# GpSimd instead of VectorE makes the low parts of the 14 row tiles

## The diff under test

The subtraction that makes the low part of a row tile moves from VectorE's program to GpSimd's, with the same operands and the same semaphores. There it stands behind the two powers of the tile and in front of the load of the next rows. The 14 items rows_i leave VectorE's order; the other orders are only broken into lines anew.

```diff
--- before.py
+++ after.py
@@ ORDER["dve"]: rows_0 to rows_13 are gone, nothing else is changed @@
-        sine Kb_0 rope_sq0 w_4 rope_sq1 w_5 gate_w rows_0 pre_0 Kb_1 rows_1 glo_0 w_6 cum_0 rope_sk pre_1 low
...
+        cols_1 wkl2 wkl3 sine Kb_0 rope_sq0 w_4 rope_sq1 w_5 gate_w pre_0 Kb_1 glo_0 w_6 cum_0 rope_sk pre_1
@@ -573,6 +575,9 @@
                 pool.wait_ge(sem("x_eps"), i + 1)
                 pool.tensor_tensor(rstd[:, u:u + 1], eps[:, u:u + 1], nhalf[:], ALU.pow).then_inc(sem("x_rstd"), 1)
                 pool.tensor_tensor(rstd2[:, u:u + 1], eps[:, u:u + 1], none[:], ALU.pow).then_inc(sem("x_rstd2"), 1)
+                pool.wait_ge(sem("xr_hi"), i + 1)
+                pool.tensor_tensor(xr[u][2][:], xr[u][0][:], xr[u][1][:].bitcast(F32), ALU.subtract
+                                   ).then_inc(sem("xr_lo"), 1)
                 if 2 <= i + 1 < NT:
                     load_rows(i + 1)
 
@@ -1324,10 +1329,6 @@
                         dve.wait_ge(sem("xc_hi"), i + 2)
                         dve.tensor_tensor(xc[u][2][:], xc[u][0][:], xc[u][1][:].bitcast(F32), ALU.subtract
                                           ).then_inc(sem("xc_lo"), 1)
-                elif name == "rows":
-                    dve.wait_ge(sem("xr_hi"), i + 1)
-                    dve.tensor_tensor(xr[u][2][:], xr[u][0][:], xr[u][1][:].bitcast(F32), ALU.subtract
-                                      ).then_inc(sem("xr_lo"), 1)
                 elif name == "Kb":
```

More of the change, by code:

```diff
@@ L129 @@
     "sp": """
-        params pos consts own0 own1 own2 own3 w_0 wkl0 w2 w_1 cols0b cols0a w_2 wlow w_3 wkl1 rows0 wkl2 cols1
-        wkl3 rows1 masks w_4 w_5 w_6 window w_7
+        params pos consts own0 own1 own2 own3 w_0 wkl0 w2 w_1 cols0b cols0a w_2 wlow w_3 wkl1 rows0 wkl2
+        cols1 wkl3 rows1 masks w_4 w_5 w_6 window w_7
     """.split(),
@@ L136 @@
     "pe": """
[L137 to L146, removed]
@@ L147 @@
-        KXd_12 span8 KXa_13 KXc_13 KXb_13 KXd_13 pv2 vC S0 S1 intra0 gla0 intra1 gla1 osum0 osum1 win0 win1
-        spread0 win2 spread1 win3 part0 part1
+        posb rstd sk sv sq0 sq1 Ka_0 Kb_0 rope_sq0 Ka_1 rope_sq1 rcol lowT_0 Kb_1 pre_0 sq2 sq3 rope_sk
+        lowT_1 cum_0 low pre_1 KXc_0 KXb_0 KXa_0 KXd_0 k0 rope_sq3 cum_1 Ka_2 score1_0 Kb_2 KXa_1 KXc_1
+        KXb_1 svT0 lowT_2 KXd_1 pre_2 k1 q1 cum_2 Ka_3 Kb_3 KXc_2 rope_sq2 lowT_3 KXb_2 KXa_2 KXd_2
+        pre_3 q0 score0 cum_3 Ka_4 Kb_4 score1_1 lowT_4 KXa_3 pre_4 KXb_3 KXc_3 KXd_3 r1 Ka_5 Kb_5 cum_4
@@ new lines @@
+        r0 svT2 lowT_5 KXc_4 pre_5 KXa_4 gk KXb_4 KXd_4 Ka_6 cum_5 Kb_6 r2 KXb_5 KXa_5 KXc_5 KXd_5 svT1
+        lowT_6 r3 pre_6 Ka_7 v1 Kb_7 cum_6 v0 lowT_7 KXb_6 KXc_6 pre_7 KXa_6 KXd_6 v2 cum_7 v3 Ka_8 Kb_8
+        KXc_7 turn11 KXb_7 KXa_7 lowT_8 KXd_7 pre_8 Ka_9 span0 cum_8 Kb_9 vB turn0 KXc_8 KXa_8 lowT_9
+        KXb_8 KXd_8 pre_9 turn10 Ka_10 Kb_10 cum_9 pv1 vA KXc_9 KXa_9 lowT_10 KXb_9 KXd_9 pre_10
+        score2_0 Ka_11 score2_1 Kb_11 pv0 cum_10 lowT_11 pre_11 span1 KXc_10 KXa_10 KXb_10 KXd_10 span2
@@ L149 @@
+        cum_11 Ka_12 Kb_12 span3 KXc_11 KXb_11 KXa_11 KXd_11 lowT_12 turn20 pre_12 span4 Ka_13 span5
+        cum_12 Kb_13 turn21 lowT_13 KXb_12 pre_13 KXc_12 span6 KXa_12 span7 cum_13 KXd_12 span8 KXa_13
+        KXc_13 KXb_13 KXd_13 pv2 vC S0 S1 intra0 gla0 intra1 gla1 osum0 osum1 win0 win1 spread0 win2
+        spread1 win3 part0 part1
     """.split(),
     "act": """
-        square0 h0 h1 square1 h2 square2 square3 w_0 wkl0 h3 w_1 cols_0 rstd w_2 w_3 sk wkl1 w2 rows_0 wkl2
-        cols_1 wkl3 sq0 sine sq1 Kb_0 w_4 gate_w lowT_0 rcol w_5 rows_1 Kb_1 pre_0 w_6 ghi_0 sq2 sq3 lowT_1
@@ L153 @@
[L153 to L161, removed]
+        square0 h0 h1 square1 h2 square2 square3 w_0 wkl0 h3 w_1 cols_0 rstd w_2 w_3 sk wkl1 w2 rows_0
+        wkl2 cols_1 wkl3 sq0 sine sq1 Kb_0 w_4 gate_w lowT_0 rcol w_5 rows_1 Kb_1 pre_0 w_6 ghi_0 sq2
@@ new lines @@
+        sq3 lowT_1 cum_0 pre_1 w_7 ghi_1 cols_2 w_8 lowb cum_1 rows_2 cols_3 Kb_2 svT0 lowT_2 w_9 pre_2
+        ghi_2 w_10 cum_2 rows_3 Kb_3 cols_4 lowT_3 w_11 pre_3 ghi_3 cum_3 rows_4 Kb_4 cols_5 lowT_4
+        pre_4 w_12 w_13 exp0 ghi_4 rows_5 cum_4 Kb_5 cols_6 svT2 lowT_5 pre_5 ghi_5 gk cum_5 exp1 rows_6
+        Kb_6 cols_7 lowT_6 w_14 w_15 svT1 w_16 pre_6 ghi_6 rows_7 Kb_7 cum_6 w_17 lowT_7 v1 pre_7 v0
+        ghi_7 cols_8 cum_7 v2 rows_8 v3 diff levels0 cols_9 Kb_8 turn11 lowT_8 pre_8 ghi_8 cum_8 rows_9
@@ L162 @@
+        turn0 Kb_9 cols_10 vB lowT_9 levels1 pre_9 ghi_9 turn10 levels2 cum_9 rows_10 Kb_10 vA cols_11
+        pv1 lowT_10 pre_10 ghi_10 rows_11 pv0 Kb_11 cum_10 lowT_11 cols_12 pre_11 ghi_11 exp2 cum_11
+        rows_12 Kb_12 levels3 cols_13 lowT_12 turn20 pre_12 ghi_12 rows_13 cum_12 Kb_13 lowT_13 turn21
+        pre_13 ghi_13 w_18 cum_13 sums pv2 vC w_19 silu w_20 S0 S1 w_21 osq0 mix osq1 orst0 orst1 w_22
+        mixhi0 mixhi1 w_23
     """.split(),
     "dve": """
-        pos posb h_lo0 h_lo1 w_0 h_lo2 rstd h_lo3 w_1 wkl0 cols_0 w_2 newton sv wkl1 w_3 tables cols_1 wkl2 wkl3
@@ L165 @@
-        sine Kb_0 rope_sq0 w_4 rope_sq1 w_5 gate_w rows_0 pre_0 Kb_1 rows_1 glo_0 w_6 cum_0 rope_sk pre_1 low
[L166 to L173, removed]
+        pos posb h_lo0 h_lo1 w_0 h_lo2 rstd h_lo3 w_1 wkl0 cols_0 w_2 newton sv wkl1 w_3 tables cols_1
@@ new lines @@
+        wkl2 wkl3 sine Kb_0 rope_sq0 w_4 rope_sq1 w_5 gate_w pre_0 Kb_1 glo_0 w_6 cum_0 rope_sk pre_1
+        low w_7 glo_1 cols_2 k0 rope_sq3 w_8 cum_1 score1_0 Kb_2 w_9 cols_3 pre_2 lowb glo_2 w_10 k1
+        cum_2 q1 Kb_3 cols_4 rope_sq2 pre_3 q_first glo_3 q0 score0 cum_3 w_11 Kb_4 score1_1 pre_4
+        cols_5 glo_4 r1 w_12 w_13 cum_4 Kb_5 cols_6 r0 pre_5 glo_5 gk cum_5 r2 Kb_6 cols_7 w_14 w_15
+        norm0 r3 pre_6 glo_6 norm1 w_16 cum_6 Kb_7 pre_7 w_17 glo_7 cols_8 cum_7 levels0 mult Kb_8
@@ L174 @@
+        cols_9 times0 pre_8 glo_8 span0 cum_8 levels1 Kb_9 levels2 cols_10 pre_9 glo_9 cum_9 times1
+        Kb_10 levels3 cols_11 pre_10 score2_0 glo_10 score2_1 Kb_11 cum_10 times2 pre_11 span1 glo_11
+        cols_12 span2 cum_11 norm2 span3 Kb_12 cols_13 times3 pre_12 span4 glo_12 span5 cum_12 Kb_13
+        pre_13 span6 glo_13 span7 cum_13 span8 w_18 sums w_19 w_20 w_21 mix oms0 oms1 ogate0 onewt0
         ogate1 onewt1 omix0 omix1 omixlo0 w_22 w_23 omixlo1
```

## The computation

```python
# x (1, 2048, 1024) f32; one layer
h = rms_norm(x, norm1_w)
z = h @ w_in                     # GLA q,k,v,r,low-rank gate; sliding-window q,k,v
o_gla = gla_mixer(...)           # 4 heads, chunked gated linear attention:
#   gk = log_sigmoid(low @ w2 + b) / 16,  b = cumsum(gk)
#   state = exp(b_last) * state + (k * exp(b_last - b))^T v     over all earlier rows
o_swa = swa_sink_mixer(...)      # window 128, partial rotary, sinks
x = x + concat(o_gla, o_swa) @ w_out
x = x + conv_ffn(rms_norm(x, norm2_w), ...)     # D_FF 2816, causal conv of width 3
out = rms_norm(x, final_norm_w)
```

## Where the time went without the edit

| what | value |
| --- | --- |
| time, median of 3 (lowest, highest) | 447.07 us (447.02, 490.61) |
| profiled execution: its time, the span of its slowest core | 444.29 us, 442.4 us |
| spans of the 8 cores in it | 438.1 to 442.4 us |
| granted TensorE clock, mean of each core | 0.986 to 0.997 |
| busy: PE, PEld, DVE, ACT, POOL | 427.9 (97%), 394.6 (89%), 345.7 (78%), 278.6 (63%), 46.2 us (10%) |
| chain that ended last, by engine | PE 83%, ACT 6%, DMA 5%, issue 2%, DVE 2%, POOL 1% |

### Its profile

How to read it: one execution, slowest core, us unless ns; L and a number is a source line. 1 busy time by engine, 2 the same in 40 slices (tenths; PEclk the granted TensorE clock), 3 DMA queues, 4 the chain that set the end, 5 groups by cost and what they waited for, 6 DMA issues and landing times.

```text
span 442.4 us, 8306 instructions; the slowest of 8 cores (438.1 to 442.4 us)
## 1 busy us (share of the span) xinstructions
PE 427.9 (97%) x3160; PEld 394.6 (89%) x3160; DVE 345.7 (78%) x636; ACT 278.6 (63%) x504; POOL 46.2 (10%) x82
## 2 busy tenths in 40 slices
PE   7999999999999998999999999999999999999995
PEld 4799899899999877887799999999999999999993
DVE  3998877876969896977577789787787888778784
ACT  5788656668847868665837656554555555555543
POOL 0012132222212222210003000000000000000001
PEclk9999999999999998999999999999999999999998
DMA  7995343636431320311965545555555555555102
GB/s 201 311 321 179 102 143 119 192 116 214 147 97 59 124 105 7 138 49 51 277 245 184 176 166 185 170 186 180 186 191 190 188 179 181 178 183 189 49 0 96
DMA packets 19973, 69.16 MB, mean 156 GB/s; under 512 B 2219, under 2 KB 2654, under 8 KB 19934
## 3 DMA queue, kind: packets, MB, share of 16 engines
q1 hardware_dynamic: 16190, 55.29, 38.4%
q0 software_dynamic: 3600, 13.11, 8.9%
q10 hardware_dynamic: 144, 0.23, 0.1%
HBM read 67.57 MB, written 1.05 MB: 155 GB/s over the span
## 4 chain that ended last, share of the span: by engine, by line
PE 83%; ACT 6%; DMA 5%; issue 2%; DVE 2%; POOL 1%; SPq 0%; POOLq 0%; DVEq 0%; ACTq 0%
PE kx_ps L594 9%; PE own_ps L594 8%; PE kx_ps L596 8%; PE kx_ps L595 8%; PE own_ps L596 8%; PE own_ps L595 8%; PE r_ps L594 4%; PE r_ps L596 4%; PE r_ps L595 4%; PE a_ps L594 4%; PE a_ps L595 4%; PE a_ps L596 4%; DMA x_rows_raw<-in_x_rows 2%; PE own_ps L749 2%; DMA w_raw<-in_stream 1%
## 5 line engine op out<-in xcount | busy, mean ns | idle before, releaser
L1302 DVE TENSOR_TENSOR w_split<-w_raw,w_split 128x1024 fp32r<-128x1024 f32 x92 | 111.9, 1218 | 11.3 <-ACT w_split L995 11.0
L995 ACT ACTIVATE w_split<-w_raw 128x1024 fp32r<-128x1024 f32 x92 | 96.0, 1047 | 1.7 <-DMA w_raw<-in_stream 1.7
L594 PE MATMUL own_ps<-h_hi,w_split 128*128 128x258 f32 (+1 forms) x320 | 91.6, 286 | 1.2 <-issue 1.2
L596 PE MATMUL own_ps<-h_hi,w_split 128*128 128x258 f32 (+1 forms) x320 | 91.2, 285 | 0.0
L595 PE MATMUL own_ps<-h_lo,w_split 128*128 128x258 f32 (+1 forms) x320 | 91.2, 285 | 0.0
L594 PEld LDWEIGHTS own_ps<-h_hi,w_split 128*128 128x128 f32 x320 | 60.4, 189 | 2.6 <-issue 1.9
L595 PEld LDWEIGHTS own_ps<-h_lo,w_split 128*128 128x128 f32 x320 | 60.4, 189 | 0.4
L596 PEld LDWEIGHTS own_ps<-h_hi,w_split 128*128 128x128 f32 x320 | 60.2, 188 | 0.0
L1249 ACT ACTIVATE conv_gate<-gate_scaled,params 128x256 f32<-128x256 f32 x22 | 13.2, 602 | 36.0 <-DVE gate_scaled L1708 36.0
L595 PE MATMUL kx_ps<-w_split,gated_hi 128*128 128x512 f32 x88 | 34.8, 395 | 0.0
L596 PE MATMUL kx_ps<-w_split,gated_lo 128*128 128x512 f32 x88 | 34.8, 395 | 0.0
(11 more groups left out here) (392 smaller groups left out, 1130.0 us busy)
## 6 DMA issues: line engine op xcount, KB each, us to landing
w_raw<-in_stream SPq DMA_DIRECT2D x92, 512.0 KB, 3.3
x_cols_raw<-in_x_cols POOLq DMA_DIRECT2D x12, 512.0 KB, 5.6
x_rows_raw<-in_x_rows POOLq DMA_DIRECT2D x12, 512.0 KB, 5.0
x_own<-in_x_own SPq DMA_DIRECT2D x4, 384.0 KB, 6.3
wkl_raw<-in_wkl SPq DMA_DIRECT2D x4, 272.0 KB, 13.0
x_rows_raw<-in_x_rows SPq DMA_DIRECT2D x2, 512.0 KB, 14.2
x_cols_raw<-in_x_cols SPq DMA_DIRECT2D x2, 256.0 KB, 10.7
x_cols_raw<-in_x_cols SPq DMA_DIRECT2D x1, 512.0 KB, 13.8
```

The costliest lines, as they stand in the source:

```text
L594: pe.matmul(dst, lhs[0], rhs[0], start=first, stop=False, skip_group_check=check)
L596: return pe.matmul(dst, lhs[1], rhs[0], start=False, stop=last, skip_group_check=check)
L995: act.activation(w_parts[slot(n)][0], w_raws[slot(n)][:], ACT.Copy).then_inc(sem("w_hi"), 1)
L1302: dve.tensor_tensor(lo, w_raws[slot(n)][:], hi.bitcast(F32), ALU.subtract).then_inc(sem("w_lo"), 1)
```

## Timing with the edit

New time over old: 1.031, so slower.

The changed kernel took 460.76 us (median of 4, 460.28 to 461.58) beside 447.15 us for the kernel before; the ratio is 1.031 (95% interval 1.029 to 1.033). It is slower by 13.6 us, five times what was forecast and outside the range of 445.8 to 455 us. Some executions of these kernels have the cores of one die, or of both, at a lower granted clock and are some per cent longer for it; differences and ratios leave them out, or go by the cores of the other die.

A forecast was written before the change was run, and what follows sets the result against it. The prediction took TensorE to bound the kernel where the change acts. 1 us given back, against 1.5 us for one late load, about 1 us for another and 1 us for the clock, made 2.5 us more: 449.5 us, range 445.8 to 455.

The forecast's parts named there:

- The subtraction by itself should stall nothing: On GpSimd, the low part is still ready some microseconds before its tile's products K^T X, so no stall.
- VectorE gives away 17.0 us, of which 1 us comes back: 14 subtractions of 1.22 us leave VectorE; TensorE is nearly full, so only 1 us of its idle time returns.
- 3.8 us for 128x1024 on GpSimd: Estimated length of the moved subtraction on GpSimd, about 3.8 us, scaled by width from 1.06 us for 128x258.
- The next row load comes late, and that costs 2.5 us: GpSimd's row load behind the subtraction: 1.5 us for the one at 159.62 us, about 1 us for another late load.
- 1 us for the clock: The clock drops in a longer TensorE stall, as it did behind the stall at this load; costs 1 us.

## Review

### Why the prediction was wrong

The forecast was 449.5 us, slower by 2.5 us, since the next row load would come late; the measured time is 460.8 us, slower by 13.6 us. The direction was right, the cause and the size were not.

**The main cause: while GpSimd subtracts, VectorE stands.** GpSimd's subtraction reads SBUF for 2.4 us, and an instruction of VectorE with both inputs in SBUF, or a copy within it, runs only when it has ended. 11 of the 14 subtractions held one up, by about 19 us in sum: a subtraction of 0.42 us took 2.67 us, a conversion of 0.29 us took 2.28 us. TensorE's waits for VectorE in the prefix rose from 1.7 to 14.1 us, though 8.9 us of these are for an input of the gate that late loads alone can hold back as well. The number that shows the cause: with VectorE still making 12 of the 14 low parts, and GpSimd making in their place a subtraction to be thrown away, 2.2 us long, four cores had a median span of 458.1 us against 445.3 us in the kernel before; with fills there (GpSimd writes zeros and reads nothing) that held the loads up for even longer, 2.75 us, it was 447.8 us. A shorter pair shows the same with an interval: two fills of 0.88 us each cost nothing (ratio 0.9998, 0.9976 to 1.0020), a subtraction of 1.74 us in their place cost 1.2% (1.008 to 1.016).

**"The subtraction by itself should stall nothing."** This is the step that failed. The prediction asked when the low part would be ready and whether TensorE would wait for it (it never did), and took GpSimd and VectorE for two engines that run side by side. It did not ask what VectorE can do in those 2.4 us. The runs showed in its place that the subtraction stalls VectorE, by about 19 us in sum over 11 of 14 tiles, and that one whose result is thrown away costs 12.8 us. The trace of the kernel before had hints: the power of 128x1 on GpSimd, 0.54 us mostly, took 1.50 us at 59.76 us, where VectorE had begun a low part of 1.22 us at 59.63 us, and the sum of 128x258 took between 0.86 and 1.26 us; the prediction used the mean of the latter as a plain cost. The Trainium skill, "SBUF — State Buffer", section "Who interferes with whom", has VectorE's second input and all of GpSimd's reads go through one shared port, which is held for the whole instruction. By that rule VectorE's subtractions have to wait, and the trace agrees, 0.42 us grown to 2.67.

**"VectorE gives away 17.0 us, of which 1 us comes back."** The 17.0 us were right as a count, but VectorE's busy time went up, from 345.7 to 348.8 us: its other instructions grew by 20.1 us. And the new time falls in bad places: a low part of 1.22 us could be done whenever VectorE had room, the block comes right behind the powers of each tile, when the conversion of the decayed keys, the low part of the columns and the gate's steps are due, for which TensorE waits soon.

**"3.8 us for 128x1024 on GpSimd."** It mostly took 2.39 us, twice VectorE's 1.22. The estimate came from the 1.06 us of a 128x258 sum; scaled by width alone that is 4.2 us and not 3.8, and the mean itself held longer ones (up to 1.26 us). This error made the late loads look worse and hid nothing of the main cause. The Trainium skill, "GPSIMD Engine Reference", section "4.1 Engine selection", puts a two-input elementwise operation on GpSimd at about twice VectorE's time; the trace agrees, 2.39 to 1.22 us.

**"The next row load comes late, and that costs 2.5 us."** 4 of 12 row loads were indeed issued right behind the subtraction. But all loads held up by 1.8 us cost nothing, and by 2.75 us some 2 us, in kernels whose VectorE was not blocked; if that holds here too, they cost some 2 us at the most. With all loads moved ahead of the subtraction, none late, the kernel still took 464.9 us (one execution), longer than the changed kernel. The term may have been of the right size and is not what the time went to.

**"1 us for the clock."** This term was too small. In the changed kernel the granted clock was 0.94 between 30 and 60 us, where the kernel before had 1.00: tile 0's block made TensorE wait for 1.8 us, and between 34 and 42 us, right behind this wait, the clock was 0.76 to 0.82. Between 180 and 210 us it was 0.90. TensorE's idle time accounts for 11.7 of the 16.0 us in the profiled execution; the other 4 us are, as far as the trace tells, work done at this clock, 0.5 us of it in a dip ahead of the first moved subtraction, which the kernel before has on some cores as well.

**What stays open.** Cutting the subtraction into eight pieces brought nothing (461.8 us): VectorE's stretches shrank from 19 to about 10 us, but GpSimd's pieces then waited for VectorE, a tile took 3.4 to 6.4 us, and the loads came that late; fills of 4.6 us in front of the loads cost some 16 us by themselves, so this agrees with the cause above. Pieces together with loads that are not held up were not tried. How the 13.6 us divide between the blocks and the loads was not measured in the changed kernel itself; the runs bound the loads' part to some 2 us only if late loads cost no more beside a blocked VectorE than without it.

### What to carry to other kernels

Elementwise work on SBUF that moves from VectorE to GpSimd may free no time on VectorE: count for every microsecond that GpSimd reads SBUF one in which VectorE can't do a two-input subtraction or a copy there, and look in the order of its work what would stand at that moment. If the profile shows the same VectorE instruction in two durations, look whether a GpSimd instruction runs over the long ones and ends with them. An engine that issues loads may be busy ahead of them for free up to a point and then very dearly (here 1.8 us and 4.6 us): measure it with fills, which read nothing.

### What the runs showed of the hardware

- The hold-up goes by what is read: with GpSimd fills of 0.88 us VectorE's two-input subtractions were never stretched, and only copies were, by 0.65 us at the most (kd_hi, 0.29 to 0.94 us, with three fills); with a GpSimd subtraction about as long as two fills, a 0.42 us subtraction took 1.82 us.
- It goes both ways: a GpSimd subtraction of 128x128 took 0.44 us at the least and 1.85 us at the most between VectorE's instructions.
- VectorE's instruction need not begin second to be the one held up. With the loads ahead of the subtraction, g_lo (0.69 us ordinarily) began at 140.24 us, GpSimd's subtraction at 140.32 us by the trace, and g_lo took 3.01 us.
- A GpSimd subtraction of 128x936 took 1.74 us with both inputs from the same tile at the same place, and 2.20 us with two different tiles (medians).
